# Triangular inverses of sixteen 128x128 matrices: from 64x64 squares on two array tiles to 32x32 squares on four

### What does this kernel compute?

```python
m = jnp.where(strict, jnp.einsum('bhnik,bhnjk->bhnij', k_beta, k) * decay, 0.0)
eye = jnp.eye(CHUNK, dtype=f32)
t_inv = lax.linalg.triangular_solve(eye + m, jnp.broadcast_to(eye, m.shape),
                                    left_side=True, lower=True, unit_diagonal=True)
u = jnp.matmul(t_inv, v * beta[..., None])
...
def step(state, inp):
    r_t, w_t, k_t, v_t, kk_t, a_t = inp
    sk = jnp.einsum('bhvk,bhk->bhv', state, kk_t)
    state = (state * w_t[:, :, None, :]
             - sk[..., None] * (kk_t * a_t)[:, :, None, :]
             + v_t[..., None] * k_t[:, :, None, :])
    return state, jnp.einsum('bhvk,bhk->bhv', state, r_t)
```

### What does the change do?

Up to block 32 the inverses now live on the four diagonal 32x32 squares of every matrix, 32 columns per matrix, so that each TensorE operand is 32x32 and each group's VectorE and ScalarE tile is 128x128 elements instead of 128x256. There are two multiplications for each of four squares where there were two for each of two. One separate step (`SQUARE`) joins the squares to 64x64: it has its own evictions, and the lower inverse `LOW` is assembled from copies. The transposed inverse is put together in `TT` from copies as well; GpSimd zeroes 96 columns of each matrix there instead of 64. The corner step is the same number of multiplications as before, and its second factor is read from `TT`. Eight ScalarE operations that make `Z` move from within the first inversion to before the last input unit.

```diff
-    m = np.zeros((P, LEVELS - 1, 2, 64), np.float32)
-    i, j = np.arange(64)[:, None], np.arange(64)[None]
-    for lv in range(LEVELS - 1):
+    m = np.zeros((P, SQUARE, 32), np.float32)
+    i, j = np.arange(32)[:, None], np.arange(32)[None]
+    for lv in range(SQUARE):
         b = 1 << lv
         low = (i // (2 * b) == j // (2 * b)) & ((i // b) % 2 == 1) & ((j // b) % 2 == 0)
-        m[:, lv, 0], m[:, lv, 1] = np.tile(low, (2, 1)), np.tile(low.T, (2, 1))
+        m[:, lv] = np.tile(low, (4, 1))
...
-        G = GU.rearrange("p (g w u t) -> p g w u t", g=4, w=2, u=4)
         lo, hi = slice(0, 64), slice(64, P)
+        SQ = [slice(32 * i, 32 * i + 32) for i in range(4)]
+        G0, G1 = (GU[:, 512 * w:512 * (w + 1)].rearrange("p (u t) -> p u t", u=16) for w in range(2))
+        LOW = GU[lo, 1024:2048].rearrange("p (u t) -> p u t", u=16)
+        WC = GU[:, 1024:2048].rearrange("p (u t) -> p u t", u=16)
...
-                WS = (xb[:, 0:1024] if v else S1).rearrange("p (g u t) -> p g u t", g=4, u=4)
+                WS = (xb[:, 0:512] if v else S1[:, 0:512]).rearrange("p (u t) -> p u t", u=16)
                 M0 = MM[:, :, 0, :] if v else MG[:, :, 0, :]
-                cell = lambda r, bank, w, q: ps[r, bank, T * w + 64 * q:T * w + 64 * q + 64]
+                units = lambda g: range(4 * g, 4 * g + 4)
+                cell = lambda i, bank, u: ps[SQ[i], bank, 32 * (u % 4):32 * (u % 4) + 32]
+                block = lambda r, bank, u: ps[r, bank, 64 * (u % 4):64 * (u % 4) + 64]
                 def seed(g):
-                    for q in range(4):
-                        for r in (lo, hi):
-                            ins = mm(cell(r, 4 + g, 0, q), M0[r, 4 * g + q, r], cst[r, K_NID2:K_NID2 + 64], start=True, stop=True)
+                    for u in units(g):
+                        for i in range(4):
+                            ins = mm(cell(i, 4 + g, u), M0[SQ[i], u, SQ[i]], cst[SQ[i], K_NID4:K_NID4 + 32], start=True, stop=True)
                     ins.then_inc(S("t_ready"), 1)
                 def first_half(l, g):
@@ -561,53 +566,58 @@
                     pe.wait_ge(S("t_done"), 28 * v + 4 * (l - 1) + g + 1)
                     if v == 0 and l == 1:
                         pe.wait_ge(S("rexp_done"), g + 1)
-                    for q in range(4):
-                        for r in (lo, hi):
-                            ins = mm(cell(r, g, 0, q), M0[r, 4 * g + q, r], G[r, g, 0, q, :], start=True, stop=True)
+                    for u in units(g):
+                        if l < SQUARE:
+                            for i in range(4):
+                                ins = mm(cell(i, g, u), M0[SQ[i], u, SQ[i]], G0[SQ[i], u, :], start=True, stop=True)
+                        else:
+                            for i in (0, 2):
+                                ins = mm(cell(i + 1, g, u), M0[SQ[i], u, SQ[i + 1]], G0[SQ[i], u, :], start=True, stop=True)
                     ins.then_inc(S("w_ready"), 1)
                 def second_half(l, g):
                     pe.wait_ge(S("w_copied"), 24 * v + 4 * (l - 1) + g + 1)
-                    for q in range(4):
-                        for r in (lo, hi):
-                            ins = mm(cell(r, 4 + g, 0, q), G[r, g, 1, q, :], WS[r, g, q, :], start=True, stop=True)
-                        if l == LEVELS - 2:
-                            for r in (lo, hi):
-                                ins = mm(cell(r, 4 + g, 1, q), WS[r, g, q, :], G[r, g, 1, q, :], start=True, stop=True)
+                    for u in units(g):
+                        if l < SQUARE:
+                            for i in range(4):
+                                ins = mm(cell(i, 4 + g, u), G1[SQ[i], u, :], WS[SQ[i], u, :], start=True, stop=True)
+                        else:
+                            mm(cell(0, 4 + g, u), WS[SQ[1], u, :], G1[SQ[1], u, :], start=True, stop=True)
+                            mm(cell(2, 4 + g, u), WS[SQ[3], u, :], G1[SQ[3], u, :], start=True, stop=True)
+                            ins = mm(cell(1, 4 + g, u), G1[SQ[1], u, :], WS[SQ[1], u, :], start=True, stop=True)
                     ins.then_inc(S("t_ready"), 1)
                 def corner_first(g):
-                    pe.wait_ge(S("t_done"), 28 * v + 4 * (LEVELS - 2) + g + 1)
-                    for q in range(4):
-                        ins = mm(cell(hi, g, 0, q), M0[lo, 4 * g + q, hi], G[lo, g, 0, q, :], start=True, stop=True)
+                    pe.wait_ge(S("t_done"), 28 * v + 4 * SQUARE + 2 * (g // 2) + 2)
+                    for u in units(g):
+                        ins = mm(block(hi, g, u), M0[lo, u, hi], LOW[:, u, :], start=True, stop=True)
                     ins.then_inc(S("w_ready"), 1)
                 def corner_second(g):
-                    pe.wait_ge(S("w_copied"), 24 * v + 4 * (LEVELS - 2) + g + 1)
-                    for q in range(4):
-                        ins = mm(cell(lo, 4 + g, 0, q), WS[hi, g, q, :], G[hi, g, 1, q, :], start=True, stop=True)
+                    pe.wait_ge(S("w_copied"), 24 * v + 4 * SQUARE + g + 1)
+                    for u in units(g):
+                        ins = mm(block(lo, 4 + g, u), WC[hi, u, :], TT[hi, u, 64:P], start=True, stop=True)
                     ins.then_inc(S("t_ready"), 1)
                 for g in range(4):
                     if v == 0:
                         pe.wait_ge(S("norm_used"), (4, 1, 2, 3)[g])
                     seed(g)
-                for l in range(1, LEVELS - 1):
+                for l in range(1, SQUARE + 1):
                     for g in range(4):
                         first_half(l, g)
                         if g:
                             second_half(l, g - 1)
                         elif l > 1:
                             second_half(l - 1, 3)
+                second_half(SQUARE, 3)
                 for g in range(4):
                     corner_first(g)
                     if g:
                         corner_second(g - 1)
-                    else:
-                        second_half(LEVELS - 2, 3)
                 corner_second(3)
...
+                    for m in range(8):
+                        ins = af(Z[:, T * m:T * (m + 1)], AA[:, T * m:T * (m + 1)], ACT.Identity, scale=par[:, P_KA + m:P_KA + m + 1], bias=omka[:, m:m + 1])
+                    ins.then_inc(S("kfac_ready"), 1)
...
-                for g in range(4):
-                    af(G[:, g, :, :, :].rearrange("p w u t -> p (w u) t"), cst[:, K_ID2:K_ID2 + 64].unsqueeze(1).broadcast_to([P, 8, 64]), ACT.Copy).then_inc(S("ti_ready"), 1)
+                af(LOW[0:32, :, 32:64], cst[0:32, K_ID4:K_ID4 + 32].unsqueeze(1).broadcast_to([32, 16, 32]), ACT.Copy, scale=0.0)
+                for n in range(2):
+                    af(G0[:, 8 * n:8 * n + 8, :], cst[:, K_ID4:K_ID4 + 32].unsqueeze(1).broadcast_to([P, 8, 32]), ACT.Copy).then_inc(S("ti_ready"), 2)
             def inverse(v):
-                WS = xb[:, 0:1024] if v else S1
-                for l in range(1, LEVELS - 1):
+                WS = xb[:, 0:512] if v else S1[:, 0:512]
+
+                def diagonal(i):
+                    af(TT[SQ[i], :, 32 * i:32 * i + 32], G1[SQ[i], :, :], ACT.Copy).then_inc(S("tt_ready"), 1)
+
+                for l in range(1, SQUARE + 1):
                     for g in range(4):
                         act.wait_ge(S("w_ready"), 24 * v + 4 * (l - 1) + g + 1)
-                        af(WS[:, T * g:T * (g + 1)], ps[:, g, 0:T], ACT.Copy, scale=-1.0).then_inc(S("w_copied"), 1)
-                    if v == 0 and l < 5:
-
-                        for m in (2 * l - 2, 2 * l - 1):
-                            ins = af(Z[:, T * m:T * (m + 1)], AA[:, T * m:T * (m + 1)], ACT.Identity, scale=par[:, P_KA + m:P_KA + m + 1], bias=omka[:, m:m + 1])
-                        ins.then_inc(S("kfac_ready"), 1)
+                        af(WS[:, P * g:P * (g + 1)], ps[:, g, 0:P], ACT.Copy, scale=-1.0).then_inc(S("w_copied"), 1)
+                act.wait_ge(S("t_done"), 28 * v + 4 * SQUARE)
+                if v < 2:
+                    act.wait_ge(S("tt_zeroed"), v + 1)
+                diagonal(2)
+                diagonal(3)
                 for g in range(4):
-                    act.wait_ge(S("w_ready"), 24 * v + 4 * (LEVELS - 2) + g + 1)
-                    af(WS[hi, T * g:T * (g + 1)], ps[hi, g, 0:T], ACT.Copy, scale=-1.0).then_inc(S("w_copied"), 1)
-                    act.wait_ge(S("t_done"), 28 * v + 4 * (LEVELS - 2) + g + 1)
-                    if v < 2 and g == 0:
-                        act.wait_ge(S("tt_zeroed"), v + 1)
-                    af(TT[hi, 4 * g:4 * g + 4, 64:P], G[hi, g, 1, :, :], ACT.Copy).then_inc(S("tt_ready"), 1)
+                    act.wait_ge(S("w_ready"), 24 * v + 4 * SQUARE + g + 1)
+                    af(WC[hi, 4 * g:4 * g + 4, :], ps[hi, g, 0:T].rearrange("p (u t) -> p u t", u=4), ACT.Copy, scale=-1.0).then_inc(S("w_copied"), 1)
+                diagonal(0)
+                diagonal(1)
...
```

(59 more changed lines are left out.)

### Where does the old version spend its time?

The page is one execution under the profiler, slowest core; times in us unless marked ns, Lnnn a source line. Parts: engine busy times, 40 slices in busy tenths (PEclk is TensorE's granted clock), DMA queues, the critical chain, the costliest instruction groups (busy, mean ns, idle before and its releaser), DMA issues.

```text
span 1570.6 us, 22967 instructions
## 1 busy us (share of the span) xinstructions
PE 1455.2 (93%) x9830; PEld 832.7 (53%) x9830; DVE 540.6 (34%) x950; ACT 302.4 (19%) x481; POOL 172.1 (11%) x43
## 2 busy tenths in 40 slices
PE   5798999999999998999999999999999999999996
PEld 5798888999898785333333333333333333333332
DVE  4385671667360444221222222222221221221222
ACT  5366444443121321000000000000000000000001
POOL 4367442000000350000000000000000000000000
PEclk8899999999999896999999999999999999999999
DMA  6445341030104752999999999999999999999993
GB/s 209 135 134 161 108 135 55 3 108 3 55 3 161 294 182 81 403 427 428 428 428 427 428 427 427 428 428 428 428 428 428 428 428 428 430 427 427 428 428 130
DMA packets 78438, 462.10 MB, mean 294 GB/s; under 512 B 5783, under 2 KB 48202, under 8 KB 53675
## 3 DMA queue, kind: packets, MB, share of 16 engines
q1 hardware_dynamic: 78379, 461.21, 72.1%
HBM read 460.15 MB, written 1.05 MB: 294 GB/s over the span
## 4 chain that ended last, share of the span: by engine, by line
PE 48%; DMA 43%; DVE 5%; ACT 2%; issue 1%; POOL 1%; SPq 1%; POOLq 0%; DVEq 0%; ACTq 0%
DMA scr<-in_w_gate_up 43%; PE ps L927 11%; PE ps L624 5%; PE ps L439 3%; PE ps L440 3%; PE ps L441 3%; PE ps L957 3%; PE ps L566 2%; PE ps L574 2%; PE ps L934 1%; PE ps L465 1%; PE ps L463 1%; DVE scr L1550 1%; SPq L276 1%; PE ps L556 0%
## 5 line engine op out<-in xcount | busy, mean ns | idle before, releaser
L927 PE MATMUL ps<-ring,arena 128*64 128x512 f32 x1536 | 345.6, 597 | 9.8 <-DMA ring<-in_w_gate_up 9.8
L927 PEld LDWEIGHTS ps<-ring,arena 128*64 128x64 f32 x1536 | 107.0, 137 | 231.6 <-issue 196.8
L957 PE MATMUL ps<-scr,arena 128*64 128x512 f32 x1024 | 226.8, 595 | 0.0
L1293 ACT ACTIVATE arena<-arena 128x512 f32<-128x512 f32 x32 | 20.2, 630 | 875.6 <-DVE arena L1730 875.6
L1730 DVE TENSOR_SCALAR arena<-ps 128x512 f32<-128x512 f32 x32 | 22.1, 692 | 442.5 <-PE ps L934 442.5
L957 PEld LDWEIGHTS ps<-scr,arena 128*64 128x64 f32 x1024 | 70.7, 137 | 152.2 <-issue 127.9
L927 PE MATMUL ps<-scr,arena 128*64 128x512 f32 x512 | 116.6, 597 | 31.9 <-DMA scr<-in_w_gate_up 31.9
L439 PE MATMUL ps<-scr_r 128*128 128x256 f32 x448 | 134.0, 299 | 8.3 <-POOL ring_r L1776 8.3
L1776 POOL TENSOR_TENSOR ring_r<-ring,scr_r 128x2048 fp32r<-128x2048 f32 x28 | 128.8, 4606 | 116.6 <-ACT scr_r L1010 116.6
L440 PE MATMUL ps<-scr_r 128*128 128x256 f32 x448 | 130.4, 291 | 0.0
L441 PE MATMUL ps<-scr_r,ring_r 128*128 128x256 f32 x448 | 130.0, 290 | 0.0
(11 more groups left out here) (364 smaller groups left out, 1653.1 us busy)
## 6 DMA issues: line engine op xcount, KB each, us to landing
ring<-in_w_gate_up SPq DMA_DIRECT2D x96, 2048.0 KB, 24.2
scr<-in_w_down SPq DMA_DIRECT2D x64, 2048.0 KB, 20.9
scr<-in_w_gate_up SPq DMA_DIRECT2D x32, 2048.0 KB, 25.9
ring<-in_w_in SPq DMA_DIRECT2D x37, 1024.0 KB, 5.3
ring<-in_proj_a SPq DMA_DIRECT2D x4, 1024.0 KB, 5.9
ring<-in_proj_b SPq DMA_DIRECT2D x2, 2048.0 KB, 8.5
ring<-in_w_out SPq DMA_DIRECT2D x2, 2048.0 KB, 12.3
cst<-in_consts SPq DMA_DIRECT2D x1, 1168.0 KB, 11.5
```

The lines of the kernel that those rows point to most:

```text
L927: ins = mm(ps[s, 4 + n % 2, :], xgT[:, par_, k, 64 * q:64 * q + 64], gu_slot(k // 2)[:, 2048 * (k % 2) + 512 * n:2048 * (k % 2) + 512 * (n ...
L957: ins = mm(ps[64 * n:64 * n + 64, 6, :], actT[:, j, 64 * h:64 * h + 64], dn_slot(h)[:, j, 512 * n:512 * (n + 1)], start=h == 0 and j == 0, ...
```

### How fast was the old version?

| what | value |
|---|---|
| median of 3 runs | 1573.57 us (1569.95 to 1573.91) |
| the profiled execution's own time | 1572.39 us |
| its span | 1570.6 us |
| TensorE (PE) busy | 1455.2 us, 93% of the span |
| TensorE weight loads (PEld) busy | 832.7 us, 53% |
| VectorE (DVE) busy | 540.6 us, 34% |
| ScalarE (ACT) busy | 302.4 us, 19% |
| GpSimd (POOL) busy | 172.1 us, 11% |
| mean granted TensorE clock | 0.969 of full speed |
| chain that ended last | PE 48%, DMA 43%, DVE 5% |

### What was expected?

VectorE was to bound the levels at 2.5 us each: seed and levels about 13 us plus tail 6.5 make 19.5 in place of 26.3, 7 us saved three times, 20 us; 1554 us predicted, range 1545 to 1576.

### Faster or slower?

Change in run time: +3.2%.

| what | before | changed |
|---|---|---|
| median of 5 runs each, same chip | 1569.95 us (1567.64 to 1573.91) | 1619.26 us (1612.59 to 1621.30) |
| ratio, 95% interval | | 1.0315 [1.0292, 1.0339] |
| span of the profiled execution | 1570.6 us | 1610.8 us |
| instructions | 22967 | 26228 |
| mean granted TensorE clock | 0.969 | 0.936 |

What follows compares the result with a forecast made beforehand.

Steps and rivals of the forecast that it cites:

- The step that failed: Levels of the three inversions: TensorE needs some 1.9 us a level, so VectorE limits at 2.5 us with waits.
- The array's term: TensorE in a level: four diagonal tiles run at once, a tile's pitch falls from 58 to about 29 ns, some 1.9 us.
- VectorE's price: VectorE at 128 columns in the levels: masked copy about 285 ns, transpose about 300; four pairs give 2.35 us a level.
- The time on the other side: Levels: tiles don't overlap four deep, a record costs 29 ns, a level 7.4 us, ending near 1619 us; slower had chance 0.14.
- The forecast gain: Three inversions: about 19.5 us in place of 26.3 each, 7 us saved three times, 20 us, reaching the kernel's end.
- The tail: Join and corners after the levels: serial join, but no level of 512-column masked copies; shrinks from 8.4 to about 6.5 us.
- The moved ScalarE work: Eight ScalarE operations, 3 us together by estimate, beside the last input unit: may give back one microsecond.

### Why was the prediction wrong?

**The cause.** The change made the kernel 3.15% slower (1619.26 against 1569.95 us) because it doubled the instructions of each level, and TensorE is supplied with them in blocks of 256, one every 3.46 to 4.0 us. A level of two blocks so took 6.9 to 8 us where the level of one block had taken 3.73. An inversion went from 832 to 1376 records (a weight load and a multiplication each), from 6.5 blocks to 10.75; 10.75 x 3.46 us is 37 us, and the three inversions took 40 to 44 us where they had taken 26 to 29. The pauses of TensorE that end in "issue" add up to 45 us within them (13.5, 16.7 and 14.7), and the inversions grew by 43.6 us. Shown by leaving out and putting back: with the products of only one square of four the kernel took 1566.1 us; with the instructions of the other three put back, but one column for each, 1620.2 us; with all instructions and every level product streaming twice the columns, 1620.5 us, and there the blocks came no closer although the granted clock was full in the levels of the third inversion.

**The step that failed.** The prediction took a level of 256 records to need 1.9 us of the array if the four tiles run at once, and then made VectorE the limit, 2.5 us a level. That TensorE gets its instructions in time was put at nothing, without a reason. It was the term that decided: 256 records are two blocks, 6.9 us or more. A level of the kernel before is just one block, and its packets in the instruction queue lie some 3.8 us apart, the pace of the levels; nothing there shows that blocks can come faster. The array's term was too small as well. The tiles do overlap, but a tile's pitch was 36 ns at full clock and 53 ns at half clock, not the 29 forecast; so a record costs 9 or 13 ns, and a level needs 2.3 or 3.4 us of the array. Most of the levels were granted half the clock, 1.2 GHz, so the array too would have come before VectorE.

**VectorE's price held.** 294 ns for the masked copy and 312 for the transpose at 128 columns were measured, 285 and 300 forecast. But it never became the limit; it waited for TensorE 18.1 us in the third inversion.

**The time on the other side was met by luck.** As the strongest way to lose, the prediction named tiles that do not overlap four deep, a record that still costs 29 ns, hence 7.4 us a level and 1619 us. The time was met, and the average cost of a record was indeed 3.46 us / 128 = 27 ns. But the reason was false: within a block a record took 9 to 13 ns. The two agree only because the 29 ns of the 64x64 products and the supply's 27 ns happen to lie close together.

**The forecast gain was out of reach even so.** With half of the level products left out and no pauses, the kernel took 1573.1 us, with three quarters left out 1566.1 us, against 1567.7 before, where 20 us of gain had been forecast. In both, the granted clock was mostly half in the seed and levels (means of 0.50 to 0.62, where the kernel before had 1.00 in its second and third inversions), each tile spent 53 ns on a record, and a level took 3.42 us instead of VectorE's 2.4. How much of this the full kernel would meet if its instructions came fast enough stays open: no run had four tiles with work and no supply limit. At the pace within a block, a level would need 3.4 us at half clock and 2.3 at full (an estimate from 13 and 9 ns a record).

**The tail.** From the products of the join that make the transposed block to the first product behind the inversion, 6.5 us had been forecast in place of 8.4. The changed kernel took 10.5 us in the third inversion (493.2 to 503.7), a pause of 1.4 us and the half clock of the corners (318 ns for a product that took 224) among it; with one square alone, and no such pause, it took 9.0. This term had the wrong sign, but it is small beside the cause.

**The moved ScalarE work** was forecast to give back up to 1 us of the gain, and did not: the first seed product started at 271.51 us after 271.40 before. And the time did reach the end, as forecast for a gain: of 43.6 us, 40.2 showed in the span.

### What carries over to other kernels?

Splitting a matrix product into more and smaller products buys array time with instructions: count the records of a stretch, divide by 128, and compare 3.5 us for each (the supply measured here) with the time that the stretch has. If TensorE's idle time ends in "issue" and the pauses come every 128 records, in the middle of groups, look at the number of instructions first: here neither the columns streamed, nor the clock, nor the evictions moved the time, and only fewer instructions did. And before halving the columns of a small product, try it in the kernel as it is: here 32 columns on 64x64 tiles gained nothing.

### What did the runs show of the hardware?

- In the inversions of the changed kernel, blocks of 256 TensorE instructions were taken up 3.46 us apart, sometimes 3.74 or 4.0. The 3.46 us were the same at half clock (0.50) and, with twice the columns, at full clock (1.00), and with one column for three of four squares. In the windows read, from 376 to 392 us, nothing but these blocks moved on the DMA queues.
- Granted clock over the levels (1.00 is 2.4 GHz, 0.50 is 1.2 GHz), third inversion: 1.00 in the kernel before (TensorE busy 17.9 of 17.9 us) and in the same with 32 of its 64 columns (16.1 of 17.2 us); 1.00 with four tiles of 32x32 and 64 columns, busy 16.1 of 29.0 us (0.94 and 0.84 in the first and second inversion); 0.56 and 0.57 with two tiles and one of 32x32 and 32 columns, busy 15.2 of 15.7 us and 14.6 of 14.7 us. No run tells why.
- A record of a 64x64 product cost 29 ns with two tiles side by side, with 64 columns and with 32 alike.
- Four 32x32 tiles with 32 columns started a record every 9 ns at full clock and every 13 ns at half clock; with 64 columns at full clock, every 14 ns.
